# GpSimd makes the gated input of the convolution, and VectorE's taps are dealt anew over its units

## The chip, the core and the metric

The kernel runs on one core of a Trainium2 chip. The metric is device time in microseconds (us) for one execution. A core has five engines with queues of their own: TensorE (PE in the profile: matmuls, with its weight loads as PEld), VectorE (DVE), ScalarE (ACT), GpSimd (POOL) and SyncE (SP, which issues DMAs). They meet through semaphores alone: an instruction may wait for a semaphore to reach a count, and may raise one when it is done. SBUF and PSUM are the core's on-chip memories; TensorE writes its results into PSUM, and VectorE or ScalarE takes them from there.

## The reference, cut to what matters

One decoder layer for 1024 prompt tokens and 8 sample tokens: three parallel branches (attention, a convolution module, attention into memory tokens), merged by sigmoid gates, then a mixture of experts. The change touches the input of the convolution branch, `glu`, and the order of the convolution's taps:

```python
def glu(a):
    u, g = jnp.split(a, 2, axis=-1)
    return u * jax.nn.sigmoid(g)

def conv_branch(hist, w_dw, b_dw, g_ln, b_ln, w_conv_out):
    y = lax.conv_general_dilated(hist, w_dw[:, None, :], window_strides=(1,), padding='VALID',
                                 dimension_numbers=('NWC', 'WIO', 'NWC'), feature_group_count=C_CONV)
    y = jax.nn.silu(layer_norm(y + b_dw, g_ln, b_ln))
    return y @ w_conv_out
...
u_p = glu(conv_in)
hist_p = jnp.concatenate([jnp.zeros((b, CONV_W - 1, C_CONV), u_p.dtype), u_p], axis=1)
...
    g = jax.nn.sigmoid(gates.astype(jnp.float32)).astype(y_mla.dtype)
    g_a, g_b, g_c = jnp.split(g, N_BRANCH, axis=-1)
    return (g_a * y_mla + g_b * y_conv + g_c * y_mem) @ w_out
```

The convolution is causal, 31 taps wide, one filter for each of 512 channels. For the sample tokens the 30 earlier values of each sequence come from `state_conv`, and one new value is appended.

## The kernel before

The program runs stages one after the other, with a barrier of all engines between them: front, tokens, sample, merge, mixer, experts. The change lies in `stage_merge`, which starts near 1090 us of the profiled span and ends near 1456.

**What the stage computes.** The merged activations are kept with features on the 128 partitions and tokens along the columns: 8 tiles of features (`KD`) by 1032 tokens, 1024 of the prompt (`SEQ`) and 8 of the sample. The tokens are cut in three groups of 344. For each branch, each tile of features and each group there is one *unit*: a gate (L1832: eight matmuls of the hidden states with a 128 wide slice of the gate weights, or a gate computed in an earlier stage and read back), the branch's output projection (L1840: four matmuls; the trace holds two records for each matmul in code, so 16 for a gate and 8 for an output), a sigmoid on ScalarE, and the product of both on VectorE, added into `mergedT`. Units 0 to 23 are the attention branch (`u < U_C`), 24 to 47 the memory branch, 48 to 71 the convolution branch, whose input has to be ready by then.

**The convolution** runs on VectorE alongside units 0 to 25. The 512 channels are four tiles (`KC`), and for each tile:

- SP fetches the two halves of `conv_in`, computed earlier, into `y` and `convT` (L1665, L1666);
- ScalarE takes the sigmoid of `y` in place (`gate_rows`, L1713) and raises `glu_sig`;
- VectorE multiplies, 1024 prompt columns into `hist` (L1775) and 8 sample columns into `hist_s` (L1776): `gated_unit`;
- VectorE runs 31 taps over `hist` into `y`, one instruction each: the first a `tensor_scalar` (L1760) that waits for both products, the thirty others `scalar_tensor_tensor` (L1763) that add onto `y`, each waiting for the one before;
- behind the last tap come three small instructions for the sample columns (L1767 to L1771).

Taps are numbered through from 0 to 123.

**What sets the order on VectorE** is a loop written by hand. Eight taps run first; then each unit u has one `merge(u)` and a number of taps. `merge(u)` waits for TensorE's output and for ScalarE's sigmoid, and raises `unit_used`:

```python
done = 8
gated_unit(0)
conv(0, done)
for u in range(U_END):
    merge(u)
    if u < KC - 1:
        gated_unit(u + 1)
    step = (3 if u < KC - 1 else 5 - (u % 5 == 0)) if u < U_C else 4
    conv(done, done + step)
```

For u < 24, `merge` is one instruction (L1785); from unit 24 on it is two (L1789 and L1791), the first of which frees the PSUM bank. At the end of unit 23 two copies bring the last rows of the gated input out of PSUM (L1805, L1806).

**What TensorE waits for.** There are two output banks, so `out` of unit u waits for `unit_used` to show merge u - 2, and a gate waits for merge u - 3. In the memory branch the gates come from memory, and unit after unit there are output matmuls only. Behind unit 26 TensorE runs the gates of the convolution branch's first tile (L1888), then the sums over the finished convolution for its layer norm (L1846), which wait for the convolution's last instruction.

**GpSimd** has little to do in the stage: three memsets, and two copies that put the sample rows of the attention outputs behind the prompt's in `oT` (L1706, L1707), before TensorE's first output matmuls, which wait for them (`o_sample`).

Of the kernel before, what the change touches and what calls it, by code (L numbers as in the profile page):

```python
# [13 lines left out]
ALU = mybir.AluOpType  # L14
# [6 lines left out]
SEQ = 1024  # L21
NT = SEQ // P
DB = 8
TOK = SEQ + DB
# [5 lines left out]
KC = CC // P  # L30
CW = 31
HIST = CW - 1
# [17 lines left out]
def spread(ap, n, at=1):  # L50

    v = ap.unsqueeze(at)
    shape = list(v.shape)
    shape[at] = n
    return v.broadcast_to(shape)
# [1535 lines left out]
def stage_merge(nc, a, o, keep):  # L1591
# [4 lines left out]
    U_C, U_B, U_END = 3 * KD, 6 * KD, 9 * KD  # L1596
# [3 lines left out]
    with Core(nc) as c:  # L1600
        ring = [c.sb(f"branch_w{r}", [P, 2 * KD, P]) for r in range(W)]
        gates = [ring[r][:, 4:2 * KD, :].rearrange("p k n -> p (k n)")[:, 0:TOK] for r in range(W)]
        oT = c.sb("oT", [P, 2, 4, TOK])
# [5 lines left out]
        hist = c.sb("hist", [P, KC, HIST + SEQ])  # L1609
        hist_s = c.sb("hist_s", [P, KC, DB, CW])  # L1610
        prod_s = c.sb("prod_s", [P, DB, CW])
        y = c.sb("y_conv", [P, KC, TOK])
        convT = c.sb("convT", [P, KC, TOK])
# [11 lines left out]
        S = {n: c.sem("m_" + n) for n in """small_in state_in cleared o_sample unit_psum sig_ready unit_used gated taps_psum taps_ready  # L1625
            state_psum state_ready glu_sig glu tap conv_s mean_psum mean_ready centred squares var_psum sqrt_ready recip normed conv_ready
            last_psum last_ready stored state_moved next_in""".split()}
# [10 lines left out]
        with c.block() as block:  # L1638
# [62 lines left out]
            @block.gpsimd  # L1701
            def _(pool):
                pool.memset(ones[:, :], 1.0).then_inc(S["cleared"], 1)
                pool.memset(hist[:, :, 0:HIST], 0.0).then_inc(S["cleared"], 1)
                pool.memset(eps[:, :], EPS).then_inc(S["cleared"], 1)
                pool.tensor_copy(oT[:, 0, :, SEQ:TOK], keep.oT_s[:, :, :]).then_inc(S["o_sample"], 1)  # L1706
                pool.tensor_copy(oT[:, 1, :, SEQ:TOK], keep.moT_s[:, :, :]).then_inc(S["o_sample"], 1)  # L1707

            @block.scalar
            def _(act):  # L1710
# [35 lines left out]
            @block.vector  # L1746
            def _(v):
                v.sem_inc(S["unit_used"], 3)
                v.wait_ge(S["cleared"], 3)

                def conv(first, to):

                    for n in range(first, min(to, NTAP)):
                        i, j = divmod(n, CW)
                        if n == 0:
                            v.wait_ge(S["small_in"], 64)
                            v.wait_ge(S["taps_ready"], 1)
                        if j == 0:
                            v.wait_ge(S["glu"], 2 * i + 2)
                            v.tensor_scalar(y[:, i, 0:SEQ], hist[:, i, 0:SEQ], taps[:, i, 0:1], b_dw[:, i:i + 1], ALU.mult, ALU.add).then_inc(S["tap"], 1)  # L1760
                            continue
                        v.wait_ge(S["tap"], n)
                        v.scalar_tensor_tensor(y[:, i, 0:SEQ], hist[:, i, j:j + SEQ], taps[:, i, j:j + 1], y[:, i, 0:SEQ],  # L1763
                                               ALU.mult, ALU.add).then_inc(S["tap"], 1)
                        if j == CW - 1:
                            v.wait_ge(S["state_ready"], 2)
                            v.tensor_tensor(prod_s[:, :, :], hist_s[:, i, :, :], spread(taps[:, i, 0:CW], DB), ALU.mult).then_inc(S["conv_s"], 1)  # L1767
                            v.wait_ge(S["conv_s"], 3 * i + 1)
                            v.tensor_reduce(y[:, i, SEQ:TOK], prod_s[:, :, :], AX.X, ALU.add).then_inc(S["conv_s"], 1)
                            v.wait_ge(S["conv_s"], 3 * i + 2)  # L1770
                            v.tensor_scalar(y[:, i, SEQ:TOK], y[:, i, SEQ:TOK], b_dw[:, i:i + 1], None, ALU.add).then_inc(S["conv_s"], 1)  # L1771

                def gated_unit(i):
                    v.wait_ge(S["glu_sig"], i + 1)
                    v.tensor_tensor(hist[:, i, HIST:], convT[:, i, 0:SEQ], y[:, i, 0:SEQ], ALU.mult).then_inc(S["glu"], 1)  # L1775
                    v.tensor_tensor(hist_s[:, i, :, HIST], convT[:, i, SEQ:TOK], y[:, i, SEQ:TOK], ALU.mult).then_inc(S["glu"], 1)  # L1776

                def merge(u):
                    g, cc = u % 3, u // 3 % KD
                    at, n = GROUPS[g]  # L1780
                    merged = keep.mergedT[:, cc, at:at + n]
                    v.wait_ge(S["unit_psum"], u + 1)
                    v.wait_ge(S["sig_ready"], u + 1)
                    if u < U_C:
                        v.tensor_tensor(merged, sig[:, g, :], pY[u % 2][:, 0:n], ALU.mult).then_inc(S["unit_used"], 1)  # L1785
                        return
                    v.wait_ge(S["unit_used"], 3 + u - 2)
                    v.wait_ge(S["gated"], 1 + u - U_C)
                    v.tensor_tensor(tmp[:, :], sig[:, g, :], pY[u % 2][:, 0:n], ALU.mult).then_inc(S["unit_used"], 1)  # L1789
                    v.wait_ge(S["unit_used"], 3 + u + 1)  # L1790
                    v.tensor_tensor(merged, merged, tmp[:, :], ALU.add).then_inc(S["gated"], 1)  # L1791

                done = 8
                gated_unit(0)
                conv(0, done)
                for u in range(U_END):
                    merge(u)
                    if u < KC - 1:
                        gated_unit(u + 1)
                    step = (3 if u < KC - 1 else 5 - (u % 5 == 0)) if u < U_C else 4  # L1800
                    conv(done, done + step)
                    done += step
                    if u == U_C - 1:
                        v.wait_ge(S["last_psum"], 1)
                        v.tensor_copy(last[:, :], pM[0:HIST, 0:CC]).then_inc(S["last_ready"], 1)  # L1805
                        v.tensor_copy(last_s[:, :], pM[0:DB, CC:2 * CC]).then_inc(S["last_ready"], 1)  # L1806
                    if u == U_MEAN:
                        v.wait_ge(S["mean_psum"], 1)
                        v.tensor_scalar(mean[:, 0:SEQ], pM[:, :], -1.0 / CC, None, ALU.mult)
                        v.tensor_scalar(mean[:, SEQ:TOK], pMs[:, 0:DB], -1.0 / CC, None, ALU.mult).then_inc(S["mean_ready"], 1)  # L1810
                        v.wait_ge(S["mean_ready"], 1)
                    if U_MEAN <= u < U_MEAN + KC:
                        i = u - U_MEAN
                        v.tensor_tensor(y[:, i, :], y[:, i, :], mean[:, :], ALU.add).then_inc(S["centred"], 1)
                    if U_VAR + 1 <= u < U_VAR + 4:
                        i = u - U_VAR - 1
                        v.wait_ge(S["sqrt_ready"], 1)
                        v.reciprocal(mean[:, i * GN:(i + 1) * GN], mean[:, i * GN:(i + 1) * GN]).then_inc(S["recip"], 1)
                    if U_VAR + 4 <= u < U_VAR + 4 + KC:
                        i = u - U_VAR - 4  # L1820
                        v.wait_ge(S["recip"], 3)
                        v.tensor_tensor(y[:, i, :], y[:, i, :], mean[:, :], ALU.mult).then_inc(S["normed"], 1)
# [1025 lines left out]
```

## Time and profile before

| | us |
|---|---|
| time, median of three runs | 2519.83 (2516.17 to 2520.28) |
| the profiled execution | 2512.91 |
| its span, first to last instruction | 2511.1 |
| TensorE matmuls busy, share of the span | 2418.1 (96%) |
| VectorE busy | 1044.8 (42%) |
| ScalarE busy | 597.2 (24%) |
| GpSimd busy | 768.6 (31%) |

Times in the trace count from the span's start. TensorE is busy nearly throughout; the other engines' shares are means over stages of different kinds. In a row of the timeline the time at which an instruction starts stands first, then how long it (or a run of x equal ones) takes; what stands in brackets is how long the engine was idle before it, and who ended that.

### The profile page before, as it was taken

Reading aid. Unit: us, or ns where it says so; the run is one execution under the profiler, and the core shown is the slowest. Engines: PE = TensorE matmul, PEld = TensorE weight load, DVE = VectorE, ACT = ScalarE, POOL = GpSimd, SP = SyncE. Lnnn points to the kernel's source line nnn. Section 1 sums busy time; section 2 is a strip of 40 time slices with the busy share of each in tenths; the row PEclk is TensorE's granted clock in tenths of the full one; section 3 lists DMA queues with packets and bytes.
Section 4 is the critical chain, followed back from the end, with each engine's and each line's share of the span. In section 5 each row is a group of like instructions: output and inputs, shape, how many; then the busy total and the mean of one; then the engine's idle time right before and its main releaser. Section 6 shows DMA issues by size and latency. Waiting matters only on the chain. (4 is left out here: it accounts for less than half of the span.)

```text
span 2511.1 us, 35803 instructions
## 1 busy us (share of the span) xinstructions
PE 2418.1 (96%) x12532; PEld 1641.9 (65%) x12532; DVE 1044.8 (42%) x2299; ACT 597.2 (24%) x1193; POOL 768.6 (31%) x574
## 2 busy tenths in 40 slices
PE   7999999999899999999999999989999999999996
PEld 4566666666654555556656666647778777877874
DVE  4233344445524343349964226643333332333331
ACT  2222333334333444210012101201111111112121
POOL 1000000000025555300000005544556555656652
PEclk9999999999999999999999999999999999999998
DMA  8111111011233232063112162048999999999996
GB/s 290 40 41 45 45 45 42 28 31 38 68 113 89 75 90 65 20 192 77 41 51 77 38 208 68 19 178 297 331 332 332 344 352 358 357 363 358 365 353 188
DMA packets 208870, 404.65 MB, mean 161 GB/s; under 512 B 51675, under 2 KB 139024, under 8 KB 192220
## 3 DMA queue, kind: packets, MB, share of 16 engines
q1 hardware_dynamic: 173220, 318.41, 36.1%
q0 software_dynamic: 27936, 72.22, 11.5%
q10 hardware_dynamic: 7536, 11.73, 1.3%
q8 instruction: 102, 1.67, 0.3%
q14 instruction: 76, 0.62, 0.1%
HBM read 342.83 MB, written 70.70 MB: 165 GB/s over the span
## 5 line engine op out<-in xcount | busy, mean ns | idle before, releaser
L2488 POOL DMA_INDIRECT mergedT<-tokens_normed,gather_rows x304 | 309.3, 1018 | 120.5 <-issue 94.8
L2687 PEld LDWEIGHTS pGe<-xT,we_g 128*128 128x128 f32 x2048 | 261.8, 191 | 33.2 <-issue 32.8
L2602 DVE STREAM_TRANSPOSE xT<-mergedT 128x1280 f32<-128x1280 f32 (+2 forms) x64 | 152.7, 2386 | 283.9 <-DMA mergedT<-tokens_normed,gather_rows 263.0
L2687 PE MATMUL pGe<-xT,we_g 128*128 128x128 f32 (+4 forms) x2048 | 270.8, 290 | 0.0
L2687 PE MATMUL pUe<-xT,we_u 128*128 128x128 f32 (+4 forms) x2048 | 267.0, 289 | 0.0
L2687 PEld LDWEIGHTS pUe<-xT,we_u 128*128 128x128 f32 x2048 | 260.7, 191 | 0.0
L1437 PE MATMUL pKs<-ws_uk,cTs 128*128 128x512 f32 x512 | 233.2, 597 | 1.2 <-issue 1.2
L1150 POOL TENSOR_TENSOR rk<-ssk,half 128x32 f32<-128x32 f32 x32 | 173.4, 5428 | 188.5 <-DVE ssk L1279 188.5
L2697 PE MATMUL pYe<-we_d,first_w 128*128 128x512 f32 x512 | 230.2, 592 | 0.8 <-DVE first_w L2608 0.8
L2548 ACT ACTIVATE mergedT<-pYe,wc 128x512 f32<-128x512 f32 x128 | 88.0, 688 | 403.0 <-PE pYe L2697 382.1
L2508 POOL DMA_INDIRECT sums<-mergedT,add_rows x64 | 103.8, 1621 | 229.1 <-issue 91.5
L1347 DVE TENSOR_REDUCE ssk<-sqs 128x8 f32<-128x512 f32 x128 | 87.6, 685 | 207.4 <-ACT sqs L1213 207.4
L1437 PEld LDWEIGHTS pKs<-ws_uk,cTs 128*128 128x128 f32 x512 | 91.9, 190 | 97.3 <-issue 96.3
L1763 DVE SCALAR_TENSOR_TENSOR y_conv<-hist,taps,y_conv 128x1024 f32<-128x1024 f32 x120 | 154.0, 1283 | 3.4
L2697 PEld LDWEIGHTS pYe<-we_d,first_w 128*128 128x128 f32 x512 | 93.2, 190 | 93.3 <-issue 93.3
L1832 PE MATMUL pGate<-hT,branch_w 128*128 128x344 f32 x480 | 143.7, 452 | 0.0
L490 POOL TENSOR_TENSOR r<-n,minus_half 128x16 f32<-128x16 f32 x9 | 26.1, 2901 | 325.4 <-DVE n L716 325.4
L1840 PE MATMUL pBranch<-oT,branch_w 128*128 128x344 f32 x384 | 118.7, 461 | 7.1 <-DVE gated L1789 5.8
L839 PE MATMUL pFill<-hT,fill_w 128*128 128x344 f32 x384 | 120.0, 456 | 4.6 <-ACT fill_out L508 4.5
L1832 PEld LDWEIGHTS pGate<-hT,branch_w 128*128 128x128 f32 x480 | 91.1, 190 | 47.4
L839 PE MATMUL pFill<-hT,first_w 128*128 128x344 f32 x384 | 119.6, 457 | 2.5 <-ACT fill_out L508 2.5
L1213 ACT ACTIVATE sqs<-pKs 128x512 f32<-128x512 f32 x128 | 76.3, 596 | 170.8 <-PE pKs L1437 168.3
(452 smaller groups left out, 3272.6 us busy)
## 6 DMA issues: line engine op xcount, KB each, us to landing
we_g<-in_w_e_gate SPq DMA_DIRECT2D x64, 1024.0 KB
we_u<-in_w_e_up SPq DMA_DIRECT2D x64, 1024.0 KB
we_d<-in_w_e_down SPq DMA_DIRECT2D x64, 1024.0 KB
mergedT<-in_cache_latent SPq DMA_DIRECT2D x96, 128.0 KB, 2.1
raw_columns<-fill_out SPq DMA_DIRECT2D x48, 172.0 KB
first_w<-in_w_in SPq DMA_DIRECT2D x12, 512.0 KB, 6.1
branch_w<-in_w_in SPq DMA_DIRECT2D x10, 512.0 KB
mergedT<-tokens_normed,gather_rows POOLq DMA_INDIRECT x304
```

Of the source, the lines that this page charges most:

```text
L839: mm = pe.matmul(pG[:, 0:GN], ring[b % 2][:, k, :], keep.hT[:, k, g * GN:(g + 1) * GN], start=k == 0, stop=k == KD - 1)
L1150: pool.tensor_tensor(rk[b % 2][:, :, g, :], ssk[b % 2][:, :, g, :], half[:, :].rearrange("p (j h) -> p j h", h=NHEAD), ALU.pow).then_inc(S ...
L1437: mm = pe.matmul(pK[n % 2][:, :], cT[b % 2][:, k, n * P:(n + 1) * P], w_uk[:, k, :], start=k == 0, stop=k == KL - 1)
L1763: v.scalar_tensor_tensor(y[:, i, 0:SEQ], hist[:, i, j:j + SEQ], taps[:, i, j:j + 1], y[:, i, 0:SEQ], ALU.mult, ALU.add).then_inc(S["tap"], 1)
L1832: pe.matmul(pG[g][:, 0:n], ring[b % W][:, 4 + k, :] if b else keep.first_w[:, k, :], keep.hT[:, k, at:at + n], start=k == 0, stop=k == KD - 1)
L1840: mm = pe.matmul(pY[u % 2][:, 0:n], ring[b % W][:, k, :], branch[:, k, at:at + n], start=k == 0, stop=k == 3)
L2488: pool.indirect_dma_start(out=xg[v % 2][:, g, :], out_offset=None, in_=quarter, in_offset=bass.IndirectOffsetOnAxis(ap=gi[v % W][:, g:g + ...
L2508: pool.indirect_dma_start(out=keep.acc_dram[:, :], out_offset=bass.IndirectOffsetOnAxis(ap=si[u % W][:, 0:1], axis=0), in_=yb[u % 2][:, 0, ...
L2548: act.activation(yb[u % 2][:, 0, half * 512:(half + 1) * 512], pY[half][:, :], ACT.Copy, scale=wc[r][:, 0:1]).then_inc(S["y_act"], 1 if n ...
L2602: v.transpose(xT[p][:, :, 0:n * GR].rearrange("p c (g i) -> p g c i", g=n), xg[p][:, 0:n, :].rearrange("p g (j c) -> p g c j", c=KD)).then ...
L2687: mm = pe.matmul(dst[p][:, f * CAP:f * CAP + n], w[r][:, k, f * P:(f + 1) * P], xT[p][:, k, 0:n], start=k == 0, stop=k == KD - 1)
L2697: mm = pe.matmul(pY[half][:, :], h[p][:, f, 0:P], wd[r][:, f, half * 512:(half + 1) * 512], start=f == 0, stop=f == 1)
```

## The change

The four pairs of products move from VectorE to GpSimd's queue, behind its memsets; each waits for the sigmoid of its tile as it did. The two copies of the sample rows are issued behind the first pair instead of ahead of it. On VectorE `gated_unit` and its calls are gone, and the number of taps behind each merge no longer makes room for them: it is 5, and 4 behind every fifth unit, from unit 0 on. The first tap of each channel tile waits for the two products on the same semaphore as before (`glu`), which GpSimd raises now. TensorE's, ScalarE's and SP's instructions stay as they are.

```diff
--- before.py
+++ after.py
@@ -1703,8 +1703,16 @@
                 pool.memset(ones[:, :], 1.0).then_inc(S["cleared"], 1)
                 pool.memset(hist[:, :, 0:HIST], 0.0).then_inc(S["cleared"], 1)
                 pool.memset(eps[:, :], EPS).then_inc(S["cleared"], 1)
-                pool.tensor_copy(oT[:, 0, :, SEQ:TOK], keep.oT_s[:, :, :]).then_inc(S["o_sample"], 1)
-                pool.tensor_copy(oT[:, 1, :, SEQ:TOK], keep.moT_s[:, :, :]).then_inc(S["o_sample"], 1)
+                def sample_rows():
+                    pool.tensor_copy(oT[:, 0, :, SEQ:TOK], keep.oT_s[:, :, :]).then_inc(S["o_sample"], 1)
+                    pool.tensor_copy(oT[:, 1, :, SEQ:TOK], keep.moT_s[:, :, :]).then_inc(S["o_sample"], 1)
+
+                for i in range(KC):
+                    pool.wait_ge(S["glu_sig"], i + 1)
+                    pool.tensor_tensor(hist[:, i, HIST:], convT[:, i, 0:SEQ], y[:, i, 0:SEQ], ALU.mult).then_inc(S["glu"], 1)
+                    pool.tensor_tensor(hist_s[:, i, :, HIST], convT[:, i, SEQ:TOK], y[:, i, SEQ:TOK], ALU.mult).then_inc(S["glu"], 1)
+                    if i == 0:
+                        sample_rows()
 
             @block.scalar
             def _(act):
@@ -1770,11 +1778,6 @@
                             v.wait_ge(S["conv_s"], 3 * i + 2)
                             v.tensor_scalar(y[:, i, SEQ:TOK], y[:, i, SEQ:TOK], b_dw[:, i:i + 1], None, ALU.add).then_inc(S["conv_s"], 1)
 
-                def gated_unit(i):
-                    v.wait_ge(S["glu_sig"], i + 1)
-                    v.tensor_tensor(hist[:, i, HIST:], convT[:, i, 0:SEQ], y[:, i, 0:SEQ], ALU.mult).then_inc(S["glu"], 1)
-                    v.tensor_tensor(hist_s[:, i, :, HIST], convT[:, i, SEQ:TOK], y[:, i, SEQ:TOK], ALU.mult).then_inc(S["glu"], 1)
-
                 def merge(u):
                     g, cc = u % 3, u // 3 % KD
                     at, n = GROUPS[g]
@@ -1791,13 +1794,10 @@
                     v.tensor_tensor(merged, merged, tmp[:, :], ALU.add).then_inc(S["gated"], 1)
 
                 done = 8
-                gated_unit(0)
                 conv(0, done)
                 for u in range(U_END):
                     merge(u)
-                    if u < KC - 1:
-                        gated_unit(u + 1)
-                    step = (3 if u < KC - 1 else 5 - (u % 5 == 0)) if u < U_C else 4
+                    step = 5 - (u % 5 == 0) if u < U_C else 4
                     conv(done, done + step)
                     done += step
                     if u == U_C - 1:
```

In the order on an engine a row is an instruction with its line, what it writes and reads, and its tile; xN stands for N of them in a row. On GpSimd, at the stage's start, the products go in ahead of the copies:

```order
 L1705 MEMSET eps 128x1
-L1706 COPY oT<-oT_s 128x4x8
-L1707 COPY oT<-moT_s 128x4x8
+L1712 TENSOR_TENSOR hist<-convT,y_conv 128x1024
+L1713 TENSOR_TENSOR hist_s<-convT,y_conv 128x8
+L1707 COPY oT<-oT_s 128x4x8
+L1708 COPY oT<-moT_s 128x4x8
+L1712 TENSOR_TENSOR hist<-convT,y_conv 128x1024
+L1713 TENSOR_TENSOR hist_s<-convT,y_conv 128x8
```

The copies moved behind the first pair; three more pairs follow them (the last two are not shown).

On VectorE, before, from merge 0 on, at the stage's start (L1785 is `merge`, L1763 a tap):

```order
L1785 TENSOR_TENSOR mergedT<-gate_sig,pBranch 128x344
L1775 TENSOR_TENSOR hist<-convT,y_conv 128x1024
L1776 TENSOR_TENSOR hist_s<-convT,y_conv 128x8
L1763 SCALAR_TENSOR_TENSOR y_conv<-hist,taps,y_conv 128x1024 x3
L1785 TENSOR_TENSOR mergedT<-gate_sig,pBranch 128x344
L1775 TENSOR_TENSOR hist<-convT,y_conv 128x1024
L1776 TENSOR_TENSOR hist_s<-convT,y_conv 128x8
L1763 SCALAR_TENSOR_TENSOR y_conv<-hist,taps,y_conv 128x1024 x3
L1785 TENSOR_TENSOR mergedT<-gate_sig,pBranch 128x344
```

and now, from the first tap on (L1768 is the first tap of a tile, L1771 a tap, L1788 `merge`):

```order
L1768 TENSOR_SCALAR y_conv<-hist,taps 128x1024
L1771 SCALAR_TENSOR_TENSOR y_conv<-hist,taps,y_conv 128x1024 x7
L1788 TENSOR_TENSOR mergedT<-gate_sig,pBranch 128x344
L1771 SCALAR_TENSOR_TENSOR y_conv<-hist,taps,y_conv 128x1024 x4
L1788 TENSOR_TENSOR mergedT<-gate_sig,pBranch 128x344
L1771 SCALAR_TENSOR_TENSOR y_conv<-hist,taps,y_conv 128x1024 x5
L1788 TENSOR_TENSOR mergedT<-gate_sig,pBranch 128x344
```

The pairs are gone, and the taps of units 0, 1 and 2 are 4, 5 and 5 where they were 3 each.

On VectorE, before, where the attention branch ends (L1805 and L1806 are the copies behind unit 23, the first L1789 is merge 24):

```order
L1763 SCALAR_TENSOR_TENSOR y_conv<-hist,taps,y_conv 128x1024 x5
L1805 COPY last_rows<-pM 30x512
L1806 COPY last_rows_s<-pM 8x512
L1789 TENSOR_TENSOR gated<-gate_sig,pBranch 128x344
L1791 TENSOR_TENSOR mergedT<-mergedT,gated 128x344
L1763 SCALAR_TENSOR_TENSOR y_conv<-hist,taps,y_conv 128x1024 x4
L1789 TENSOR_TENSOR gated<-gate_sig,pBranch 128x344
L1791 TENSOR_TENSOR mergedT<-mergedT,gated 128x344
L1763 SCALAR_TENSOR_TENSOR y_conv<-hist,taps,y_conv 128x1024 x2
```

and now:

```order
L1771 SCALAR_TENSOR_TENSOR y_conv<-hist,taps,y_conv 128x1024 x5
L1805 COPY last_rows<-pM 30x512
L1806 COPY last_rows_s<-pM 8x512
L1792 TENSOR_TENSOR gated<-gate_sig,pBranch 128x344
L1794 TENSOR_TENSOR mergedT<-mergedT,gated 128x344
L1771 SCALAR_TENSOR_TENSOR y_conv<-hist,taps,y_conv 128x1024
L1775 TENSOR_TENSOR prod_s<-hist_s,taps 128x248
```

Behind merge 24 there were six taps left, in two portions, and there is one now.

## Rows read from the trace of the kernel before

**Rows 1.** Timeline where the convolution ends: start, us, engine, line, [idle before <-releaser].
```profile
1254.64 2.48 PE L1840 MATMUL pBranch<-oT,branch_w 128*128 128x344 f32 x8
...
1273.26 0.49 DVE L1789 TENSOR_TENSOR gated<-gate_sig,pBranch 128x344 f32<-128x344 f32 x1
...
1273.90 4.92 PE L1840 MATMUL pBranch<-oT,branch_w 128*128 128x344 f32 x8 [5.21 <-DVE gated L1789]
...
1283.76 0.23 DVE L1771 TENSOR_SCALAR y_conv<-y_conv,taps 128x8 f32<-128x8 f32 x1
...
1292.54 7.03 PE L1846 MATMUL pM<-y_conv,ones 128*128 128x512 f32 x16
```

**Rows 2.** TensorE's waits for VectorE in the stage: us in total, times, longest.
```profile
PE pBranch L1840 <- DVE gated L1789: 5.8, 2, 5.2
...
PE pBranch L1840 <- DVE mergedT L1785: 1.3, 1, 1.3
```

**Rows 3.** Busy time by stretch, its first line naming the columns.
```profile
core 0: us, PE busy (x) PEld busy (x) DVE busy (x) ACT busy (x) POOL busy (x), PEclk, DMA share, GB/s
...
1120.00:1200.00 80.00, 80.00 (x279) 52.53 (x278) 78.39 (x79) 6.58 (x14) 0.00 (x0) 1.00 0.33 93
```

**Rows 4.** Timeline of the stage's start, merge 0 at 1114.24, merge 4 at 1137.92.
```profile
1102.81 1.23 DVE L1775 TENSOR_TENSOR hist<-convT,y_conv 128x1024 f32<-128x1024 f32 x1 [15.74 <-ACT y_conv L1713]
...
1104.27 0.81 DVE L1760 TENSOR_SCALAR y_conv<-hist,taps 128x1024 f32<-128x1024 f32 x1
...
1108.72 4.89 PE L1840 MATMUL pBranch<-oT,branch_w 128*128 128x344 f32 x16
...
1113.92 1.06 ACT L1713 ACTIVATE y_conv<-y_conv 128x1032 f32<-128x1032 f32 x1 [2.06 <-DMA convT<-raw_columns]
1114.24 0.51 DVE L1785 TENSOR_TENSOR mergedT<-gate_sig,pBranch 128x344 f32<-128x344 f32 x1
...
1115.02 1.23 DVE L1775 TENSOR_TENSOR hist<-convT,y_conv 128x1024 f32<-128x1024 f32 x1 [0.28 <-ACT y_conv L1713]
...
1116.24 3.92 DVE L1763 SCALAR_TENSOR_TENSOR y_conv<-hist,taps,y_conv 128x1024 f32<-128x1024 f32 x3
...
1124.38 1.06 ACT L1713 ACTIVATE y_conv<-y_conv 128x1032 f32<-128x1032 f32 x1 [3.78 <-DMA convT<-raw_columns]
...
1137.92 0.50 DVE L1785 TENSOR_TENSOR mergedT<-gate_sig,pBranch 128x344 f32<-128x344 f32 x1
```

**Rows 5.** Timeline, merges 9, 10 and 11, with 5 and 4 taps between.
```profile
1171.66 0.50 DVE L1785 TENSOR_TENSOR mergedT<-gate_sig,pBranch 128x344 f32<-128x344 f32 x1
...
1178.56 0.50 DVE L1785 TENSOR_TENSOR mergedT<-gate_sig,pBranch 128x344 f32<-128x344 f32 x1
...
1184.14 0.50 DVE L1785 TENSOR_TENSOR mergedT<-gate_sig,pBranch 128x344 f32<-128x344 f32 x1
```

**Rows 6.** GpSimd's groups of the whole span: xcount | busy us, mean ns | idle before.
```profile
L1150 POOL TENSOR_TENSOR rk<-ssk,half 128x32 f32<-128x32 f32 x32 | 173.4, 5428 | 188.5 <-DVE ssk L1279 188.5
...
L2028 POOL MEMSET zero<- 128x1024 f32 x1 | 1.0, 952 | 0.0
...
L1706 POOL COPY oT<-oT_s 128x32 f32<-128x32 f32 x1 | 0.2, 216 | 0.0
```

**Rows 7.** Timeline of two collisions, and two lines' durations, min/median/max ns.
```profile
735.85 21.64 POOL L1150 TENSOR_TENSOR rk<-ssk,half 128x32 f32<-128x32 f32 x4 [54.03 <-DVE ssk L1279]
736.20 0.18 DVE L1279 SCALAR_TENSOR_TENSOR ssk<-ssk,sskr 128x32 f32<-128x32 f32 x1
...
1560.89 0.22 DVE L2182 TENSOR_TENSOR record_place<-record_place,rank_raw 128x64 f32<-128x64 f32 x1
1560.89 0.65 POOL L2034 TENSOR_TENSOR r_f<-n_f,minus_half 128x1 f32<-128x1 f32 x1 [2.63 <-DMA slot_records<-record,record_row]
...
L2034 POOL TENSOR_TENSOR r_f<-n_f,minus_half x9: 551/568/652, 1479.3 to 1610.3; 128x1 f32<-128x1 f32 x8, 8x1 f32<-8x1 f32 x1
...
L2182 DVE TENSOR_TENSOR record_place<-record_place,rank_raw x9: 214/224/232, 1510.1 to 1641.8; 128x64 f32<-128x64 f32 x8, 8x64 f32<-8x64 f32 x1
```

## The prediction

> **What bounds the kernel now.** The change lies in the merge stage. I read that stage's timeline first around the place where the convolution ends, because VectorE works there for two customers: it runs the convolution's taps, and it takes each finished output block out of PSUM (`merge`), without which TensorE may not write the next block but one. The reader should look for an idle stretch in brackets on a TensorE row. There is one that matters: the eight matmuls of unit 26 start at 1273.90 after 5.21 us of nothing, and the releaser named is VectorE's L1789, the merge of unit 24 [rows 1]. The list of TensorE's waits in the stage says the same in one line, 5.8 us in two waits for L1789, the longest 5.2, and it adds a 1.3 us wait for L1785 at the stage's start [rows 2]. Next comes the table by stretches: from 1120 to 1200 VectorE is busy 78.39 us of 80 and TensorE all 80.00 [rows 3]. The two engines run side by side at nearly the same pace, and VectorE has 2% to spare: whatever is put into its queue ahead of merge 24 comes out as a later merge 24, and TensorE pays for it at unit 26. What VectorE does behind merge 24 is not paid: the last step of the convolution starts at 1283.76, and TensorE, which then works on gates, comes to its sums over the convolution at 1292.54 [rows 1], 8.5 us later.
>
> So the price of the change is the shift of one instruction, merge 24, now at 1273.26. From unit 26 on TensorE runs its chain with VectorE waiting for it, stages are divided by a barrier, and I let the shift pass to the end one to one.
>
> **The change part by part.** *Off VectorE:* four pairs L1775/L1776. The first takes from 1102.81 to the first tap at 1104.27, 1.46 us; the three others stand at merges 0, 1 and 2, 1.22 us each, from 1115.02 to the next tap at 1116.24 [rows 4].
>
> *Taps spread anew:* before, each of units 0 to 2 held one pair and 3 taps; now unit 0 holds 4 taps and units 1 and 2 hold 5. Counted from the order, 118 taps stand ahead of merge 24 before and 123 now. A unit with 5 taps and its merge takes 6.90 us (1171.66 to 1178.56), one with 4 takes 5.58 (1178.56 to 1184.14) [rows 5]. From merge 0 to merge 4 the kernel before takes 1137.92 - 1114.24 = 23.68 us [rows 4, 5]. Now that stretch is one unit with 4 taps and three with 5: 5.58 + 3 x 6.90 = 26.28. From merge 4 to merge 24 both kernels hold 96 taps, three changes of channel and twenty merges, so 135.3 us either way. **Second term: +2.6 us** at merge 24. The edit removes 3.7 us in front of it and puts five taps, 6.6 us, there instead; the taps that are no longer left behind merge 24 stood where they cost nothing.
>
> *On GpSimd, the first pair:* VectorE's first tap now waits for GpSimd. VectorE has nothing else queued that could run, and behind the tap stand seven more and merge 0, for which TensorE waits. No row shows GpSimd multiply a wide tile. From below: its 128x1024 memset, which only writes, takes 0.952 us; from above: its only TENSOR_TENSOR rows are powers, 5.43 us for 32 columns [rows 6]. I take 2.2 us, near the memset, since a product is as cheap as a write and a power is not: two operands read by turns are two passes of 0.95, and the rest is start-up. The small tile of 8 columns I take at 0.2, as the copy of 32 columns (0.216) [rows 6]. **First term: 2.2 + 0.2 - 1.46 = +0.9 us**; between -0.3 (a memset's time) and +4.2 (a power's). The Trainium skill, GPSIMD Engine Reference, section 3.1, has 4497 ns for a two-input add over 2048 columns; half of that, an estimate, would be 2.25 us and the term the same; no run here shows it.
>
> *Copies of the sample rows* now stand behind the first pair in GpSimd's queue, two of 0.216 us [rows 6]. They are done near 1102.8 + 2.4 + 0.4 = 1105.6; TensorE's first use is at 1108.72, held by the DMA [rows 4]. Three microseconds of cover; nothing if it holds, and without it each microsecond would only fill the slack that unit 26 has anyway. ScalarE's and SP's queues keep their order; no DMA moves.
>
> *Pairs 1 to 3* now run beside the taps. Their three sigmoids start 5.2 us apart, the first at 1113.92 and the last at 1124.38 [rows 4], so GpSimd is ready about 1115.0, 1120.3 and 1125.5, and the second channel's first tap comes only after unit 4, past 1140. Their length is hidden. What is not clear is whether they take something from VectorE while they run. Every tap reads two operands in SBUF (`hist` and `y`), and so does the product. The trace has one near collision of that kind: at 1560.89 GpSimd's one-element power and VectorE's L2182, two SBUF operands, start together; the power takes 0.65 us against a median of 0.568 of its nine [rows 7]. That is 0.08 us in which GpSimd waited, and VectorE's row is its usual 0.22 (median 0.224 of nine). Against it: at 736.20 a scalar_tensor_tensor of VectorE runs its normal 0.18 us inside a GpSimd power that began at 735.85 [rows 7]; but that power reads only 32 columns and may have had them by then, while a 1024-column product reads all the time. I therefore take it that two such instructions don't read at the same time. Then a product of GpSimd gets in when a tap ends, and the next tap waits for it: 3 x (2.2 + 0.2) = 7.2 us, less some 0.2 each for a merge that reads PSUM and can run beside it. **Third term: +6.5 us**; from 0 (no sharing) to 3 x (2.86 + 0.2) = 9.2 (three passes of 0.95 instead of two).
>
> The rule that speaks for it is in the Trainium skill, SBUF — State Buffer, section Who interferes with whom: a VectorE instruction with two SBUF inputs and a GpSimd instruction that reads SBUF exclude each other for a whole instruction, and the later one blocks. The longer power agrees with it (+0.08 us); the row at 736.20 does not, if taken at its word. By the page the sum would be as mine, without it 6.5 us less.
>
> *Sum at merge 24:* 0.9 + 2.6 + 6.5 = **+10.0 us**. TensorE meets parts of it early: merge 0 comes later by 0.9, merges 2 and 3 by some 5 to 10, so units 4 to 6 will show waits of about 2 us each. They don't add, since TensorE still reaches unit 26 well before merge 24. After the idle stretch TensorE runs slow either way: unit 26's eight matmuls take 4.92 us against 2.48 for unit 22's [rows 1], and a longer wait leaves that as it is, give or take a microsecond.
>
> The profiled execution took 2512.91 us (span 2511.1), 0.3% under the median of 2519.83 of three runs from 2516.17 to 2520.28. The shift goes onto the median: 2519.8 + 10.0 = **2529.8 us**, 0.4% slower.
>
> **The rivals.** (a) *No sharing.* GpSimd's products run beside the taps and VectorE feels nothing. For: the 0.18 us row [rows 7]. Against: the longer power in the same group. Price: 0.9 + 2.6 = +3.5 us, 2523.3 us, not slower by what can be told. It decides as soon as pairs 1 to 3 cost VectorE under 1.5 us together.
> (b) *Partly shared.* Both engines slow down for a while, a product's reads taking turns with a tap's: something like one pass of 0.95 us each, 3 x 0.95 = 2.9, so +6.4 us, 2526.2. Nothing in the rows speaks for a share rather than a turn.
> (c) *The taps move without a price, and it is faster.* If merge 24 were as many taps behind as before, it would come 3 x 1.22 - 0.9 = 2.8 us earlier: 2517.0. The order shows five taps more ahead of it, so this needs a wait of VectorE before merge 24 that the trace doesn't have.
> (d) *A slow product.* If GpSimd's product takes near a power's 5.43 us, the first term is +4.2 and the third up to 3 x 5.63 = 16.9: +23.7, 2543.5 us. The memset row speaks against it.
>
> **How the numbers follow.** Measurement of this kernel can tell about 0.2%, 5 us, from no change. Chances: forecast 0.53, (a) 0.34, (b) 0.07, (c) 0.03, (d) 0.03. Slower by over 0.2%: 0.53 and 0.03 whole, most of (b) (0.05), a fifth of (a), where the first term is near its upper bound (0.07): 0.68. Faster: 0.03, (c) and a draw of the runs. Same: the rest, 0.29. The range reaches down to (a) with the first term at its lower bound, 2519.8 + 2.3 = 2522, less up to 3 us since two runs shown lie that far apart: 2519; up to the forecast with the third term at 9.2, and with 2.86 us in the first: 2533.5. The forecast's own range is 2524 to 2533.5.
>
> **What would show it.** A GpSimd product of 2 to 2.5 us; the first tap near 1105.2 of that profile; between merges 0 and 4 taps that take over 2 us, or stand 2 us behind the one before, once for each pair; GpSimd's products stretched by up to a tap, 1.3 us. Merge 24 about 10 us later than now, and TensorE's largest wait in the stage at unit 26 longer than 5.2 us. Rival (a) shows all taps at 1.28 us, merge 24 near 1277. If merge 24 comes earlier than 1273, or TensorE's wait at unit 26 shrinks, the count of taps that I rest on is not what decides.

## The result, and the profile after

Eight runs of each kernel on the same chip: 2526.81 us now (2524.84 to 2529.73) against 2517.13 us before (2513.25 to 2520.28). The ratio is 1.0037, 95% interval 1.0027 to 1.0048: slower by 9.7 us, or 0.37%. The forecast was +10.0 us, and the time of 2529.8 that it gave stands 3.0 us above the measured one, for the most part since more runs of the kernel before brought its median down from 2519.83 to 2517.13.

The two profiled executions differ by 12.5 us of span (2523.6 against 2511.1). The merge stage starts 2.2 us later in the second (1092.83 against 1090.61, GpSimd's first memset), after stages that are the same in both: that is scatter between executions. The stage itself, from that memset to the first one of the next stage, takes 376.80 us against 366.66: **+10.1 us**. These two memsets, first of the kernel before, then of the one after:

```profile
1090.61 0.21 POOL L1703 MEMSET ones<- 128x128 f32 x1 [46.90 <-POOLq L74]
...
1457.27 0.21 POOL L2027 MEMSET ones_f<- 128x128 f32 x1 [365.97 <-POOLq L74]
```

```profile
1092.83 0.21 POOL L1703 MEMSET ones<- 128x128 f32 x1 [46.90 <-POOLq L74]
...
1469.63 0.20 POOL L2027 MEMSET ones_f<- 128x128 f32 x1 [338.40 <-POOLq L74]
```

The timeline of the kernel after, at the stage's start. L1712 and L1713 are GpSimd's two products, L1768 the first tap, L1771 the other taps, L1788 `merge`; columns as in [rows 4].

```profile
1105.38 2.35 POOL L1712 TENSOR_TENSOR hist<-convT,y_conv 128x1024 f32<-128x1024 f32 x1 [12.16 <-ACT y_conv L1721]
...
1108.04 0.81 DVE L1768 TENSOR_SCALAR y_conv<-hist,taps 128x1024 f32<-128x1024 f32 x1 [18.75 <-POOL hist_s L1713]
...
1117.21 3.10 POOL L1712 TENSOR_TENSOR hist<-convT,y_conv 128x1024 f32<-128x1024 f32 x1 [9.01 <-ACT y_conv L1721]
...
1118.02 0.50 DVE L1788 TENSOR_TENSOR mergedT<-gate_sig,pBranch 128x344 f32<-128x344 f32 x1
1118.44 8.88 DVE L1771 SCALAR_TENSOR_TENSOR y_conv<-hist,taps,y_conv 128x1024 f32<-128x1024 f32 x4
...
1118.67 2.55 PE L1840 MATMUL pBranch<-oT,branch_w 128*128 128x344 f32 x8 [2.75 <-DVE mergedT L1788]
...
1120.27 1.19 POOL L1713 TENSOR_TENSOR hist_s<-convT,y_conv 128x8 f32<-128x8 f32 x1
...
1122.43 2.49 POOL L1712 TENSOR_TENSOR hist<-convT,y_conv 128x1024 f32<-128x1024 f32 x1 [0.97 <-ACT y_conv L1721]
...
1127.24 0.50 DVE L1788 TENSOR_TENSOR mergedT<-gate_sig,pBranch 128x344 f32<-128x344 f32 x1
1127.66 8.78 DVE L1771 SCALAR_TENSOR_TENSOR y_conv<-hist,taps,y_conv 128x1024 f32<-128x1024 f32 x5
1127.67 2.41 POOL L1712 TENSOR_TENSOR hist<-convT,y_conv 128x1024 f32<-128x1024 f32 x1 [1.60 <-ACT y_conv L1721]
...
1127.89 2.55 PE L1840 MATMUL pBranch<-oT,branch_w 128*128 128x344 f32 x8 [2.04 <-DVE mergedT L1788]
...
1136.36 0.50 DVE L1788 TENSOR_TENSOR mergedT<-gate_sig,pBranch 128x344 f32<-128x344 f32 x1
1136.78 6.56 DVE L1771 SCALAR_TENSOR_TENSOR y_conv<-hist,taps,y_conv 128x1024 f32<-128x1024 f32 x5
...
1137.01 4.25 PE L1840 MATMUL pBranch<-oT,branch_w 128*128 128x344 f32 x8 [1.94 <-DVE mergedT L1788]
...
1150.16 0.51 DVE L1788 TENSOR_TENSOR mergedT<-gate_sig,pBranch 128x344 f32<-128x344 f32 x1
```

Look at the runs of taps. Five taps at 1136.78 take 6.56 us, as before the change; four at 1118.44 take 8.88 and five at 1127.66 take 8.78. In the first of these lie GpSimd's products of the second and third tile, in the other that of the fourth. Two narrower windows of the same timeline cut single taps out, and the list of the line shows the longest of all, with min/median/max in ns:

```profile
1118.44 2.95 DVE L1771 SCALAR_TENSOR_TENSOR y_conv<-hist,taps,y_conv 128x1024 f32<-128x1024 f32 x1
...
1122.75 3.26 DVE L1771 SCALAR_TENSOR_TENSOR y_conv<-hist,taps,y_conv 128x1024 f32<-128x1024 f32 x1
...
L1771 DVE SCALAR_TENSOR_TENSOR y_conv<-hist,taps,y_conv x120: 1276/1285/3499, 1108.9 to 1286.3; 128x1024 f32<-128x1024 f32 x120
```

Three taps of 120, one for each product beside the taps, and together 2.95 + 3.26 + 3.50 - 3 x 1.285 = 5.85 us longer than usual.

Where the convolution ends, the same view answers [rows 1] (L1792 is the first instruction of merge 24), and the list of TensorE's waits for VectorE in the stage answers [rows 2]:

```profile
1277.94 2.55 PE L1840 MATMUL pBranch<-oT,branch_w 128*128 128x344 f32 x8 [1.63 <-DVE mergedT L1788]
...
1285.38 0.49 DVE L1792 TENSOR_TENSOR gated<-gate_sig,pBranch 128x344 f32<-128x344 f32 x1
...
1286.02 4.93 PE L1840 MATMUL pBranch<-oT,branch_w 128*128 128x344 f32 x8 [5.54 <-DVE gated L1792]
...
1288.43 0.23 DVE L1779 TENSOR_SCALAR y_conv<-y_conv,taps 128x8 f32<-128x8 f32 x1
...
1304.91 7.03 PE L1846 MATMUL pM<-y_conv,ones 128*128 128x512 f32 x16
```

```profile
PE pBranch L1840 <- DVE mergedT L1788: 8.4, 4, 2.8
PE pBranch L1840 <- DVE gated L1792: 6.1, 2, 5.5
```

Counted from the start of the first product (1105.38 now, 1102.81 before), merge 24 starts at 180.00 us against 170.45: **+9.55 us**. TensorE's waits for VectorE are 14.5 us against 7.1. The convolution ends 16.3 us ahead of TensorE's sums, where it was 8.5 us before (each from the end of its last step): VectorE's work behind merge 24 is shorter and nobody gains.

### The profile page after: what moved, and what is told of

It is laid out like the page before. It is cut to its first block and busy times, and to the rows that moved or that the text cites. A ratio compares the mean times of both kernels' runs of the same rounds, so it can differ in the third digit from the quotient of the medians.

```text
span 2523.6 us, 35803 instructions
## 1 busy us (share of the span) xinstructions
PE 2423.2 (96%) x12532; PEld 1645.9 (65%) x12532; DVE 1045.7 (41%) x2291; ACT 596.7 (24%) x1193; POOL 781.2 (31%) x582
## 5 line engine op out<-in xcount | busy, mean ns | idle before, releaser
L2687 PEld LDWEIGHTS pGe<-xT,we_g 128*128 128x128 f32 x2048 | 261.8, 191 | 33.2 <-issue 33.2
L2687 PE MATMUL pGe<-xT,we_g 128*128 128x128 f32 (+4 forms) x2048 | 270.8, 291 | 0.0
L2687 PE MATMUL pUe<-xT,we_u 128*128 128x128 f32 (+4 forms) x2048 | 267.0, 289 | 0.0
L2687 PEld LDWEIGHTS pUe<-xT,we_u 128*128 128x128 f32 x2048 | 260.8, 191 | 0.0
L1771 DVE SCALAR_TENSOR_TENSOR y_conv<-hist,taps,y_conv 128x1024 f32<-128x1024 f32 x120 | 159.9, 1332 | 3.4
L1840 PE MATMUL pBranch<-oT,branch_w 128*128 128x344 f32 x384 | 120.7, 467 | 14.5 <-DVE mergedT L1788 8.4
```

The costliest lines, as they stand in the source:

```text
L1840: mm = pe.matmul(pY[u % 2][:, 0:n], ring[b % W][:, k, :], branch[:, k, at:at + n], start=k == 0, stop=k == 3)
L2687: mm = pe.matmul(dst[p][:, f * CAP:f * CAP + n], w[r][:, k, f * P:(f + 1) * P], xT[p][:, k, 0:n], start=k == 0, stop=k == KD - 1)
```

## The experiments

Each kernel's stage was read in the same two ways. "Merge 24" counts from the first product of the same trace, or from what stands in its place; "stage" is from the stage's first memset on GpSimd to the next stage's.

| kernel | merge 24, us | against before | stage, us | against before | time against before, 95% interval |
|---|---|---|---|---|---|
| before | 170.45 | | 366.66 | | |
| after | 180.00 | +9.55 | 376.80 | +10.1 | 1.0037 (1.0027 to 1.0048) |
| e1, taps alone | 176.56 | +6.11 | 373.42 | +6.8 | 1.0029 (1.0016 to 1.0041) |
| e2, products alone | 173.42 | +2.97 | 369.95 | +3.3 | 1.0014 (1.0005 to 1.0023) |
| e3, sum in PSUM | 174.85 | +4.40 | 370.66 | +4.0 | 1.0019 (1.0010 to 1.0028) |
| e4, memsets | 172.61 | +2.16 | 369.72 | +3.1 | one run, 3347.45 us |
| e5, copies | 174.46 | +4.01 | 370.63 | +4.0 | one run, 2524.37 us |
| e6, fewer taps ahead | 167.15 | -3.30 | 361.56 | -5.1 | 0.9984 (0.9975 to 0.9993) |
| e7, e3 with fewer ahead | 165.72 | -4.73 | 359.49 | -7.2 | 0.9969 (0.9958 to 0.9979) |

My theory had two halves: what is put ahead of merge 24 is paid by TensorE at unit 26, one to one; and a GpSimd product excludes a tap because both read two operands in SBUF. The rivals: the deal of the taps is free; the products beside the taps cost nothing; a GpSimd product holds up VectorE whatever VectorE reads.

**e1: the taps alone.** The kernel before, with the new number of taps behind each merge:

```diff
-                    step = (3 if u < KC - 1 else 5 - (u % 5 == 0)) if u < U_C else 4
+                    step = 5 - (u % 5 == 0) if u < U_C else 4
```

> The kernel before with the changed kernel's number of taps behind each merge; the products stay on VectorE. My theory (everything ahead of merge 24 in VectorE's queue is paid by TensorE at unit 26): five taps of 1.31 us more ahead of merge 24, so +6.6 us there, counted from the first product, and +6.6 us in time (0.26%). The rival (the deal of the taps is free, the cost lies in GpSimd's products alone): no change.

Time 2524.27 us against 2517.37: +6.9 us; merge 24 +6.1. Nothing moved to GpSimd here, and no tap is long:

```profile
L1763 DVE SCALAR_TENSOR_TENSOR y_conv<-hist,taps,y_conv x120: 1275/1285/1286, 1109.1 to 1284.3; 128x1024 f32<-128x1024 f32 x120
```

So the new deal of the taps, which adds no work, costs by itself most of what the whole change costs. The rival that calls it free falls. The size is 0.5 us under the five taps, for the most part because VectorE no longer stands 0.28 us at the second sigmoid as in [rows 4].

**e2: the products alone.** The changed kernel with the old number of taps, the same line of the diff turned round.

> The changed kernel with the old number of taps, 3 behind each of merges 0 to 2: the products alone move to GpSimd. By the changed kernel's rows the first tap comes 1.2 us later and the three products beside the taps cost VectorE 5.8 us, while three pairs of 1.22 us are gone: 1.2 + 5.8 - 3.7 = +3.4 us at merge 24 and in time. If the products beside the taps cost nothing that lasts: 1.2 - 3.7 = -2.5 us.

Time 2521.22 us against 2517.37: +3.9 us; merge 24 +3.0. VectorE is rid of three pairs of 1.2 us and comes out later all the same; its longest tap takes 3.40 us, near the after kernel's 3.50:

```profile
L1771 DVE SCALAR_TENSOR_TENSOR y_conv<-hist,taps,y_conv x120: 1273/1285/3399, 1110.2 to 1288.5; 128x1024 f32<-128x1024 f32 x120
```

The two parts, +6.11 (e1) and +2.97, make 9.08 of the 9.55 at merge 24. Most of the rest is the wait at the second sigmoid, which both kernels save and the whole change can save only once.

**e3: the running sum in PSUM.** The changed kernel, but the taps of the first tile, which are those that run beside the products, add up in a bank pair of PSUM that is free then. Such a tap is the same instruction with one operand in SBUF and one in PSUM (TensorE waits for the tile's last tap before it uses that bank pair again):

```diff
+                        acc = pM[:, 0:SEQ] if i == 0 else y[:, i, 0:SEQ]
                         if j == 0:
                             v.wait_ge(S["glu"], 2 * i + 2)
-                            v.tensor_scalar(y[:, i, 0:SEQ], hist[:, i, 0:SEQ], taps[:, i, 0:1], b_dw[:, i:i + 1], ALU.mult, ALU.add).then_inc(S["tap"], 1)
+                            v.wait_ge(S["state_ready"], 2)
+                            v.tensor_scalar(acc, hist[:, i, 0:SEQ], taps[:, i, 0:1], b_dw[:, i:i + 1], ALU.mult, ALU.add).then_inc(S["tap"], 1)
...
-                        v.scalar_tensor_tensor(y[:, i, 0:SEQ], hist[:, i, j:j + SEQ], taps[:, i, j:j + 1], y[:, i, 0:SEQ],
+                        v.scalar_tensor_tensor(acc if j < CW - 1 else y[:, i, 0:SEQ], hist[:, i, j:j + SEQ], taps[:, i, j:j + 1], acc,
                                                ALU.mult, ALU.add).then_inc(S["tap"], 1)
...
                         pe.wait_ge(S["glu"], 2 * KC)
+                        pe.wait_ge(S["tap"], CW)
```

> The changed kernel, but the running sum of the first channel tile lies in PSUM (the bank pair that is free then), so that the taps that run beside GpSimd's products read one operand in SBUF and one in PSUM; the last tap of the tile writes it to SBUF. If two SBUF operands are what excludes GpSimd: all taps near 1.28 us, products 2.3 us without waits, merge 24 at +1.2 + 2.6 = +3.8 us against before, time +3.8 us. If a GpSimd product holds up any VectorE instruction: three taps near 3 us as in the changed kernel and +9.5 us.

Merge 24 is at +4.4 us, where 3.8 was expected if two SBUF operands are what collides and 9.5 otherwise; time 2522.81 us, +5.4. By groups of instructions, VectorE's taps of the first tile and GpSimd's products in the stage (xcount | busy us, mean ns):

```profile
L1773 DVE SCALAR_TENSOR_TENSOR pM<-hist,taps,pM 128x1024 f32<-128x1024 f32 x29 | 37.4, 1288 | 0.8
...
L1770 DVE TENSOR_SCALAR pM<-hist,taps 128x1024 f32<-128x1024 f32 x1 | 1.3, 1346 | 18.7 <-POOL hist_s L1713 18.7
...
L1712 POOL TENSOR_TENSOR hist<-convT,y_conv 128x1024 f32<-128x1024 f32 x4 | 9.5, 2368 | 26.7 <-ACT y_conv L1721 26.7
L1713 POOL TENSOR_TENSOR hist_s<-convT,y_conv 128x8 f32<-128x8 f32 x4 | 0.8, 211 | 0.0
```

The collision is gone on both sides: 29 taps of 1288 ns on the average, products at 2368 ns where the four of the after kernel mean 2588, the small ones at 211 ns where three of them took 1.19 to 1.21 us. The 0.6 us above the expected is the first tap, 1.346 us into PSUM against 0.81 into SBUF. Same work and same instructions, the running sum elsewhere: 5.15 us at merge 24. With the sum the tap's write moves to PSUM too, so the kernel alone doesn't tell its read from its write. The trace after does: merge 0 writes to SBUF and reads one operand there, and it took its usual 0.50 us at 1118.02, beside the product that began at 1117.21.

**e4: memsets in place of the products.** GpSimd then writes the same tile and reads nothing.

```diff
-                    pool.tensor_tensor(hist[:, i, HIST:], convT[:, i, 0:SEQ], y[:, i, 0:SEQ], ALU.mult).then_inc(S["glu"], 1)
-                    pool.tensor_tensor(hist_s[:, i, :, HIST], convT[:, i, SEQ:TOK], y[:, i, SEQ:TOK], ALU.mult).then_inc(S["glu"], 1)
+                    pool.memset(hist[:, i, HIST:], 1.0).then_inc(S["glu"], 1)
+                    pool.memset(hist_s[:, i, :, HIST], 1.0).then_inc(S["glu"], 1)
```

> The changed kernel with GpSimd's products replaced by memsets of the same tiles (it leaves the gated input out: the convolution runs over ones). GpSimd writes 128x1024 without reading. If what is shared is the reading: all taps 1.28 us, the memsets 0.95 us, merge 24 at -0.3 + 2.6 = +2.3 us against before. If writes exclude each other too: three taps longer by up to 0.95 us each, +5 us.

Merge 24 at +2.2 us. A memset begins within a run of taps, and neither is longer:

```profile
1117.42 5.24 DVE L1771 SCALAR_TENSOR_TENSOR y_conv<-hist,taps,y_conv 128x1024 f32<-128x1024 f32 x4
1117.57 0.95 POOL L1712 MEMSET hist<- 128x1024 f32 x1 [10.40 <-ACT y_conv L1721]
...
L1771 DVE SCALAR_TENSOR_TENSOR y_conv<-hist,taps,y_conv x120: 1276/1285/1286, 1107.9 to 1279.5; 128x1024 f32<-128x1024 f32 x120
```

What collides is reading. The whole time of this kernel (3347 us) says nothing, since other values reach the router, and the experts' matmuls (L2687) then run 4096 times where the kernel before has 2048; up to the stage's end its rows can be compared.

**e5: copies in place of the products.** GpSimd reads one operand where the product reads two.

```diff
-                    pool.tensor_tensor(hist[:, i, HIST:], convT[:, i, 0:SEQ], y[:, i, 0:SEQ], ALU.mult).then_inc(S["glu"], 1)
-                    pool.tensor_tensor(hist_s[:, i, :, HIST], convT[:, i, SEQ:TOK], y[:, i, SEQ:TOK], ALU.mult).then_inc(S["glu"], 1)
+                    pool.tensor_copy(hist[:, i, HIST:], convT[:, i, 0:SEQ]).then_inc(S["glu"], 1)
+                    pool.tensor_copy(hist_s[:, i, :, HIST], convT[:, i, SEQ:TOK]).then_inc(S["glu"], 1)
```

> The changed kernel with GpSimd's products replaced by copies of one factor (it leaves the sigmoid factor of the gated input out). GpSimd reads one operand in SBUF where the product reads two. If any reading by GpSimd excludes a tap's second operand: three taps longer by about a copy's time (near 1 us), merge 24, counted from GpSimd's first instruction, at some +2.3 + 3 x 0.9 = +5 us against before. If it takes two operands on GpSimd's side: all taps 1.28 us and +2.3 us, as with the memsets.

One operand is enough. Three taps, in two runs, are longer, the longest takes 1.94 us, and the copies wait in their turn:

```profile
1117.97 5.89 DVE L1771 SCALAR_TENSOR_TENSOR y_conv<-hist,taps,y_conv 128x1024 f32<-128x1024 f32 x4
...
1118.37 1.78 POOL L1712 COPY hist<-convT 128x1024 f32<-128x1024 f32 x1 [10.64 <-ACT y_conv L1721]
1120.09 1.19 POOL L1713 COPY hist_s<-convT 128x8 f32<-128x8 f32 x1
...
1124.21 7.58 DVE L1771 SCALAR_TENSOR_TENSOR y_conv<-hist,taps,y_conv 128x1024 f32<-128x1024 f32 x5
...
L1771 DVE SCALAR_TENSOR_TENSOR y_conv<-hist,taps,y_conv x120: 1272/1285/1943, 1108.4 to 1281.7; 128x1024 f32<-128x1024 f32 x120
```

Merge 24 is at +4.0 us, 1 us under what I expected: I had given each copy 0.9 us of a tap. The run of four is 5.89 us instead of 5.24, so 0.65 for one copy, and the run of five 7.58 instead of 6.56, so 1.02 for two. The copy reads `convT`, which no tap touches, so it isn't a tile that both engines read that makes them wait.

**e6: fewer taps ahead of merge 24.** If the first half of the theory holds, it also says how to make the kernel before faster: move taps behind merge 24, into the 8.5 us in which nobody waits for the convolution.

```diff
-                done = 8
+                done = 7
...
-                    step = (3 if u < KC - 1 else 5 - (u % 5 == 0)) if u < U_C else 4
+                    step = (3 if u < KC - 1 else 5 - (u % 5 == 0) - (u == 22) - 2 * (u == 23)) if u < U_C else 6
```

> The kernel before (products on VectorE), with four taps fewer ahead of merge 24: seven ahead of merge 0, one less behind unit 22, two less behind unit 23, and six behind each unit from 24 on. If merge 24 is what TensorE pays for and what stands behind it is free: merge 24 four to five us earlier, TensorE's wait at unit 26 under 2.5 us instead of 5.2, no slow matmuls after it, and 6 to 7 us less time than before (0.25%). If the time hangs on the convolution's end instead: no change.

2514.15 us against 2518.10 in the same comparison: -4.0 us, and -5.1 in the stage. The way is as expected, the size under it:

```profile
1117.74 1.22 DVE L1775 TENSOR_TENSOR hist<-convT,y_conv 128x1024 f32<-128x1024 f32 x1 [1.76 <-ACT y_conv L1713]
...
1273.16 2.55 PE L1840 MATMUL pBranch<-oT,branch_w 128*128 128x344 f32 x8 [2.86 <-DVE gated L1789]
...
1288.30 0.23 DVE L1771 TENSOR_SCALAR y_conv<-y_conv,taps 128x8 f32<-128x8 f32 x1
...
1289.43 7.03 PE L1846 MATMUL pM<-y_conv,ones 128*128 128x512 f32 x16
```

TensorE's wait at unit 26 falls to 2.86 us, and its eight matmuls then take 2.55 us and not 4.92: the slow ones are gone with the wait (the granted clock over these matmuls was 0.51 before, so 1.2 GHz nearly throughout, and is 1.00 here, so 2.4), which is why the stage gained more than merge 24. The merge came only 3.3 us earlier because VectorE, with one tap less in front, now stands 1.76 us at the second sigmoid, which waits for its DMA (0.28 us before, [rows 4]), and 0.42 us at the fourth (none before). The convolution now ends under 1 us ahead of the sums, so there is little left to move.

**e7: both remedies.** e3 with five taps ahead of merge 0 and 115 ahead of merge 24:

```diff
-                done = 8
+                done = 5
...
-                    step = 5 - (u % 5 == 0) if u < U_C else 4
+                    step = 5 - (u % 5 == 0) - (u in (16, 22)) - 2 * (u == 23) if u < U_C else 6
```

> GpSimd makes the products, the first tile's running sum lies in PSUM (as in the run with that name), and the taps are dealt so that 115 stand ahead of merge 24 and five ahead of merge 0. If taking the products off VectorE is worth something once they don't collide with the taps: TensorE's waits at units 2 and 26 nearly gone and 6 to 8 us less time than before, up to 1 us less than with the products on VectorE and fewer taps ahead. If the collision is not what the sum in PSUM removes: slower than that run by some 4 us or more.

2509.96 us against 2518.10: -8.1 us, -7.2 in the stage, faster than both kernels of this case. TensorE waits for VectorE 2.8 us in the stage, in two waits:

```profile
PE pBranch L1842 <- DVE gated L1794: 2.8, 2, 2.2
```

The wait at unit 2 is gone, as expected; the one at unit 26 is still 2.19 us, where I had expected nearly none. Against e6, merge 24 is another 1.4 us earlier and the stage 2.1 us shorter. Six of e7's eight runs are under the lowest of e6's (2511.55), so it is the faster of the two; that the medians differ by 4.2 us and not by 2.1 I would not read, for the two intervals overlap. What makes it faster is not shown to be GpSimd: e6 lost some 1.9 us at the sigmoids because it keeps only seven taps ahead of merge 0, more than the 1.4 us at merge 24. A kernel with the products on VectorE, eight taps ahead of merge 0 and all four fewer taps further on was not run; it may do as well.

## Why the prediction was right

The forecast was +10.0 us at merge 24, by three terms; the trace after has +9.55.

**First term, +0.9 us for the first pair.** Measured +1.2: the first tap stands 2.66 us behind the first product's start (1108.04 against 1105.38), where it stood 1.46 before. The product takes 2.35 us, not 2.2 (two passes were my estimate; e5's copy, with one operand, takes 1.03 us alone), and 0.14 us lie between the small product's end and the first tap, which I had left out; on VectorE such a step stood within the 1.46. The copies of the sample rows were done at 1108.20 and TensorE's first use came at 1111.13, so their cover held.

**Second term, +2.6 us for the new deal of the taps.** From merge 0 to merge 4 the trace after has 1150.16 - 1118.02 = 32.14 us against 23.68, so 8.46 more; less the 5.85 of the long taps that is 2.6. From merge 4 to merge 24 it has 135.2 us where I wrote 135.3. e1 shows this half of the theory by itself: five taps more ahead of merge 24, with the pairs still there, and 6.9 us of time.

**Third term, +6.5 us for the collisions** (7.2 less three times 0.2 is 6.6, and the range's upper end by its own terms 2533.2). Measured 5.85, in the three taps and no others. I had counted the small product of 8 columns in, at 0.2 us each, and it costs VectorE nothing: it waits a whole tap (1.19 us instead of 0.20) and then slips in, and the tap behind it takes its usual time. That each of the three taps was held about 2 us, not 2.2, depends on where a product falls: the one at 1117.21 waited first for the tap that ran, and then ran beside merge 0, which reads PSUM, before the next tap wanted to start. The sum came within 0.45 us because the first term was 0.3 too small and the third 0.65 too large: the mechanism is borne out, so close a size is in part luck.

The uncertain step was whether sharing exists at all, with one row for it and one against [rows 7]. The row for it was weaker than I wrote. I called it the one near collision of its kind, and the trace before has two more of the same pair of lines, in which neither engine shows a delay:

```profile
1527.01 0.57 POOL L2034 TENSOR_TENSOR r_f<-n_f,minus_half 128x1 f32<-128x1 f32 x1 [2.60 <-DMA slot_records<-record,record_row]
1527.04 0.23 DVE L2182 TENSOR_TENSOR record_place<-record_place,rank_raw 128x64 f32<-128x64 f32 x1
...
1543.93 0.57 POOL L2034 TENSOR_TENSOR r_f<-n_f,minus_half 128x1 f32<-128x1 f32 x1 [2.67 <-DMA slot_records<-record,record_row]
...
1544.03 0.23 DVE L2182 TENSOR_TENSOR record_place<-record_place,rank_raw 128x64 f32<-128x64 f32 x1
```

So the choice was a bet, at a chance of 0.53, and the runs settle it. The tap and the product don't read SBUF at the same time when the tap has two operands there (after, e2); it takes only one operand on GpSimd's side (e5); it is not so for a GpSimd instruction that only writes (e4), nor for a tap with one operand in PSUM (e3). The rule of the Trainium skill that the prediction weighed (SBUF — State Buffer, Who interferes with whom) says just this, and here is its number: 1.285 us become 2.95, 3.26 and 3.50. The row at 736.20, which seemed to speak against it, fits if a power over 32 columns is done reading long before it is done, and so do the two above, with one column; that part is argued, no run took it apart.

**The early waits** I had put at units 4 to 6, about 2 us each, and called harmless. They came at unit 2 (2.75 us; 1.27 before), unit 3 (2.04) and unit 4 (1.94), with one more of 1.63 at unit 25. The places were wrong by a unit or two because the products of the second and third tile both fell into the taps of unit 0: the first collision kept VectorE there until the second product came. One thing I had not seen: behind its wait at unit 4 TensorE's eight matmuls take 4.25 us, with a mean granted clock of 0.60 from 1137.0 to 1141.3, so most of that stretch ran at 1.2 GHz and not at 2.4. Just before, TensorE had stood idle for 1.94 us, and for 2.04 us at unit 3. Like the waits this was swallowed, since TensorE still came to unit 26 5.54 us too early.

**One to one to the end.** +9.55 at merge 24, +10.1 in the stage, +9.7 in time: no later slack took any of it back. 0.35 us of the stage's 10.1 lie ahead of the first product; e1, which leaves GpSimd alone, has 0.37 there, so they are no price of the move. It is one to one only while the matmuls of unit 26 stay slow, as they do here: where they don't, in e6 and e7, the stage gained 1.8 and 2.4 us more than merge 24.

## What to carry to other kernels

When two engines run side by side at the same pace, look for the one instruction of the slower queue that the faster engine waits for; only what stands ahead of it costs, and work can be moved behind it for nothing until its own reader comes. Before an elementwise product goes to GpSimd, look at what VectorE reads meanwhile: if its instructions take two operands from SBUF, a product of 1.2 us on VectorE can cost VectorE 2 us from over there. Where the running sum lay in PSUM (e3, e7), that collision was gone.

## What the runs showed of the hardware that I had not expected

- A GpSimd product of 128x8 took 0.20 us alone and 1.19 to 1.21 us beside taps: it waited for a whole tap, yet the tap behind it kept its 1.285 us. The wide product of 128x1024 took 2.35 us alone and held a tap for 1.66 to 2.21 us.
- A product and a tap that begin within 10 ns of each other (1127.67 and 1127.66): GpSimd went first, 2.41 us against 2.35 alone, and the tap took 3.50 us. In the collision of [rows 7], also within 10 ns, it was VectorE that kept its time.
- A tap that adds into PSUM takes 1288 ns, against 1285 with the sum in SBUF; a first tap, a `tensor_scalar`, takes 1346 ns into PSUM against 809 into SBUF.
